# The expert activation beside attention: tanh on ScalarE and three small VectorE operations in place of the gelu table

### What is the reference?

```python
def peer_ffn(h, w_q, subkeys, u_tab, v_tab):
    ...
        gate = jax.nn.softmax(top_s, axis=-1)
        u = u_tab[eidx]
        v = v_tab[eidx]
        act = jax.nn.gelu(jnp.einsum("chkd,cd->chk", u, hc).astype(jnp.float32))
        return jnp.einsum("chk,chkd->cd", (gate * act).astype(v.dtype), v)
```

### What was edited?

For the groups beside attention (q < AT_MERGE, 51 per layer) the dots are turned into d + 0.044715 d^3 on VectorE right after they are formed; ScalarE takes the tanh of that; VectorE multiplies the dots by half the gate ahead of the wait for the tanh, and then by (1 + tanh). The other groups keep the gelu.

```diff
+GELU_CUBE, GELU_SCALE = 0.044715, 0.7978845608028654
...
-                act.activation(gel[:, c:c + w], dots[:, c:c + w], ACT.Gelu_apprx_tanh).then_inc(u_act.sem, 1)
+                if q < AT_MERGE:
+                    act.activation(gel[:, c:c + w], gel[:, c:c + w], ACT.Tanh, scale=GELU_SCALE).then_inc(u_act.sem, 1)
+                else:
+                    act.activation(gel[:, c:c + w], dots[:, c:c + w], ACT.Gelu_apprx_tanh).then_inc(u_act.sem, 1)
...
+                    if q < AT_MERGE:
+                        c, w = g.slots[0] % (2 * SLOTS), len(g.slots)
+                        dot, inner = dots[:, c:c + w], gel[:, c:c + w]
+                        v.drain()
+                        v.scalar_tensor_tensor(out=inner, in0=dot, scalar=GELU_CUBE, in1=dot, op0=ALU.mult, op1=ALU.mult)
+                        v.drain()
+                        v.scalar_tensor_tensor(out=inner, in0=inner, scalar=1.0, in1=dot, op0=ALU.add, op1=ALU.mult)
                     v.drain().then_inc(u_done.sem, 1)
...
-                    v.wait_ge(u_act.sem, u_act.at(l, q + 1))
-                    v.tensor_tensor(out=wgt[:, c:c + w], in0=gel[:, c:c + w], in1=GT[:, n:n + w], op=ALU.mult)
+                    if q < AT_MERGE:
+                        dot = dots[:, c:c + w]
+                        v.scalar_tensor_tensor(out=dot, in0=dot, scalar=0.5, in1=GT[:, n:n + w], op0=ALU.mult, op1=ALU.mult)
+                        v.drain()
+                        v.wait_ge(u_act.sem, u_act.at(l, q + 1))
+                        v.scalar_tensor_tensor(out=wgt[:, c:c + w], in0=gel[:, c:c + w], scalar=1.0, in1=dot, op0=ALU.add,
+                                               op1=ALU.mult)
+                    else:
+                        v.wait_ge(u_act.sem, u_act.at(l, q + 1))
+                        v.tensor_tensor(out=wgt[:, c:c + w], in0=gel[:, c:c + w], in1=GT[:, n:n + w], op=ALU.mult)
                     v.drain().then_inc(wgt_ok.sem, 1)
```

### Where does the old version spend its time?

One profiled execution on the slowest core, in us unless ns is written; L12 is line 12 of the kernel. 1 busy time (PEld: TensorE's weight loads), 2 busy tenths in 40 slices (PEclk: granted clock), 3 DMA queues, 4 the chain that ended last, 5 costly groups with the idle time before them and its releaser, 6 DMA issues.

```text
span 5496.6 us, 45496 instructions
## 1 busy us (share of the span) xinstructions
PE 4441.6 (81%) x14068; PEld 2505.9 (46%) x14068; DVE 3522.8 (64%) x7774; ACT 1226.4 (22%) x3034; POOL 1522.8 (28%) x1290
## 2 busy tenths in 40 slices
PE   7989999989978666666689799898998776666665
PEld 5846864445544222222268488544555432222222
DVE  1932177755568888886638312887556688888765
ACT  1132147621121111111111311665111211111111
POOL 0000013222323444445400000232223234444453
PEclk9989999999989888888899899999999998888887
DMA  4133458778887999999921334687788789999997
GB/s 166 58 132 133 143 199 311 285 279 301 315 305 300 422 421 421 421 418 422 386 98 54 121 121 140 247 314 269 281 300 336 275 347 421 421 421 421 417 421 299
DMA packets 227571, 1589.38 MB, mean 289 GB/s; under 512 B 26112, under 2 KB 28416, under 8 KB 47872
## 3 DMA queue, kind: packets, MB, share of 16 engines
q0 software_dynamic: 184320, 1342.26, 61.8%
q1 hardware_dynamic: 43008, 244.21, 12.4%
HBM read 1581.66 MB, written 4.72 MB: 289 GB/s over the span
## 4 chain that ended last, share of the span: by engine, by line
PE 45%; DMA 27%; DVE 17%; ACT 4%; issue 4%; DVEq 2%; POOL 1%; SPq 0%; POOLq 0%; ACTq 0%
DMA B<-tables,R 17%; PE ps L533 10%; PE ps L523 10%; DMA A<-tables,R 6%; PE ps L675 5%; PE ps L540 5%; DVE B L1551 4%; PE ps L580 4%; PE ps L661 3%; DVE A L1585 2%; DMA H<-tables,R 2%; PE ps L553 2%; PE ps L738 1%; DVE H L1551 1%; DMA B<-ws 1%
## 5 line engine op out<-in xcount | busy, mean ns | idle before, releaser
L523 PE MATMUL ps<-B,R 128*128 128x512 f32 x2344 | 1285.0, 696 | 430.3 <-ACT R L962 430.0
L489 POOL DMA_INDIRECT B<-tables,R x794 | 927.7, 1168 | 2189.5 <-PE ps L523 1057.8
L1551 DVE SCALAR_TENSOR_TENSOR B<-B,M 128x1024 f32<-128x1024 f32 x794 | 955.8, 1223 | 286.3 <-DMA B<-tables,R 268.3
L523 PEld LDWEIGHTS ps<-B,R 128*128 128x128 f32 x2344 | 504.2, 223 | 1131.8 <-issue 600.1
L533 PE MATMUL ps<-H,B 128*128 128x384 f32 (+1 forms) x2048 | 578.0, 436 | 18.2 <-DMA B<-ws 17.3
L523 PE MATMUL ps<-A,R 128*128 128x512 f32 x712 | 402.9, 712 | 193.0 <-ACT R L962 193.0
L523 PE MATMUL ps<-H,R 128*128 128x512 f32 x712 | 405.7, 699 | 180.3 <-ACT R L962 180.3
L489 POOL DMA_INDIRECT A<-tables,R x274 | 328.8, 1200 | 581.4 <-PE ps L523 342.1
L533 PEld LDWEIGHTS ps<-H,B 128*128 128x128 f32 x2048 | 391.3, 191 | 203.9 <-issue 37.1
L956 ACT ACTIVATE T<-T 128x2 f32<-128x2 f32 (+1 forms) x448 | 91.8, 205 | 1631.9 <-DVEq L1553 1630.3
L962 ACT ACTIVATE R<-cs,A 128x128 f32<-128x128 f32 x954 | 327.7, 393 | 539.8 <-DVEq L1574 537.3
(11 more groups left out here) (237 smaller groups left out, 4923.9 us busy)
## 6 DMA issues: line engine op xcount, KB each, us to landing
B<-ws SPq DMA_DIRECT2D x120, 1024.0 KB, 5.1
B<-ws SPq DMA_DIRECT2D x128, 768.0 KB, 4.3
B<-tables,R POOLq DMA_INDIRECT x794, 16.9
A<-tables,R POOLq DMA_INDIRECT x274, 16.8
R<-tabs SPq DMA_DIRECT2D x2, 2176.0 KB, 14.6
H<-tables,R POOLq DMA_INDIRECT x196, 16.2
x<-xin SPq DMA_DIRECT2D x1, 2560.0 KB, 9.3
y<-M SPq DMA_DIRECT2D x1, 2560.0 KB, 7.9
```

The lines of the kernel that those rows point to most:

```text
L489: pool.indirect_dma_start(out=ring[s], out_offset=None, in_=tables[:, :], in_offset=bass.IndirectOffsetOnAxis(ap=EI[:, n:n + 1], axis=0),) ...
L523: mm = pe.matmul(ps[:, bk + c, :], diag[PE_AT[n] % DIAGS], v_row[:, c * 512:(c + 1) * 512], start=(n % SLOTS == 0), stop=(PE_AT[n] + 1 == ...
L1551: v.scalar_tensor_tensor(out=u_row, in0=u_row, scalar=1.0, in1=h2[:, g.tile, :], op0=ALU.mult, op1=ALU.mult, accum_out=dots[:, o:o + 1])
```

### How long did it take before?

| | us |
|---|---|
| median of 3 runs | 5499.03 (5487.23 to 5500.65) |
| the profiled execution | 5498.36 |
| its span | 5496.6 |
| busy: TensorE / VectorE / ScalarE | 4441.6 / 3522.8 / 1226.4 |
| L956, 448 gelus on ScalarE | 91.8 busy, 205 ns each |
| L1573, idle of VectorE ahead of the 448 multiplications | 265.4, of it 258.5 ended by L956 |
| beside attention in the second layer, 3440 to 3825 us | VectorE 305.61, ScalarE 251.00 busy |

### What was predicted before the run?

The prediction took VectorE to set the pace beside attention: +51 us in steps with selection, near zero in the others, -20 to -25 given back by waits, net about +28 us, so 5527 us, range 5500 to 5555.

### Faster or slower?

Run time went up by 0.88%.

The kernel became slower: 5547.6 us, median of 4 runs (5543.99 to 5552.27), against 5495.26 us (5487.23 to 5500.65) before; the recorded ratio is 1.0088, 95% interval 1.0071 to 1.0104 (the two medians alone give 1.0095).

A forecast was written before the change was run, and what follows sets the result against it.

The forecast's parts named there:

- VectorE sets the pace beside attention: Stage beside attention, expert slots interleaved with softmax units: VectorE sets the pace, busy 308.9 of 390 us.
- The loads go, and little of them was on the path: ScalarE beside attention: some 200 table loads, about 250 us, should go, but little of that is on the path.
- The other way that the prediction named: Beside attention: loads hold up more, VectorE's idle beyond gaps, some 85 us, vanishes against 76 us added; near 5480; faster 0.08.
- The added operations at 0.75 us a group: VectorE beside attention: three added 128x2 operations with a drain each cost an estimated 0.75 us a step.
- 51 us in the steps that carry a piece of the expert selection, near zero in the others: Beside attention: 68 steps with selection add 51 us; 34 others gain about 0.4 to 1 us, pay 0.75 each.
- 20 to 25 us given back by the waits for rows and at the heads of the tiles: Both layers: slower steps give gathers more time, returning half of roughly 40 us of row and tile-head waits, -20 to -25.
- The stages behind it pass the delay on: Merge and gather stages behind the stage beside attention: they pass on its delay of about 28 us net.

### Why was the prediction right, and where its sizes were off?

The forecast was a slower kernel, 5527 us, in a range of 5500 to 5555; measured were 5547.6 us, slower by 0.88%. The main cause is VectorE's three small operations: with them alone added and the gelu kept the kernel took 5553.86 us, 1.0100 times the time before, and with the tanh alone and no VectorE operation it took 5483.96 us, 0.9966 times. The mechanism was right, its size was not: the forecast counted 28 us on top of 5499.03, and the measured median lies 48.6 us above that. The range was wide enough to take this in.

**VectorE sets the pace beside attention.** Right. VectorE is the engine whose added work shows up in the time: in the stretches beside attention, both layers together, its busy time rose by 43.6 us and the stretches by 33.6, while ScalarE's busy time fell by 247 us.

**The loads go, and little of them was on the path.** Right. 192 loads, 246 us of ScalarE, disappeared, and with the tanh in place of the gelu and nothing else changed the stretches beside attention shortened by only 17.5 us. VectorE had waited 9.1 and 10.0 us in the two layers for the gelu; the rest of the loads held it up little, since they ran while it did its dot products and its selection. The other way that the prediction named, to a faster kernel, was that VectorE's idle time would take up the added work; its idle time there fell by 10 us of 144.7.

**The added operations at 0.75 us a group.** Right, a little high: 0.16 us each with gaps of about 0.07 us, 0.70 us a group. With one of the three left out the kernel took 5523.45 us. The Trainium skill's advice on VectorE is to keep the count of operations small ("VectorE: DVE Perf Modes", Rules for kernel authors); these numbers agree with it.

**51 us in the steps that carry a piece of the expert selection, near zero in the others.** The split was right. A step runs from one gate product to the next. The 51 us were 68 steps at 0.75 us; there were 66, at 0.70 us, or 46 us. These steps became only 33.6 us longer, as waits of 12.3 us went in them: 7.6 for gathered rows and 4.7 for the gelu, which the prediction, from one row without a wait, had put at nothing there. The other steps became 0.2 us shorter: the operations fill the time for which VectorE had waited for the gelu. The tanh without the operations made them 18.4 us shorter, the operations took 18.2 back.

**20 to 25 us given back by the waits for rows and at the heads of the tiles.** Mis-sized. In both layers the waits for gathered rows fell by 12.3 us (33.7 to 21.4), and VectorE's waits for TensorE at the heads of the tiles by 3.2 (21.2 to 18.0; one of 1.8 us was added elsewhere). This term and the one before were both too large, and their errors partly cancel: net +28 us was forecast, and beside attention the kernel lost 33.6.

**The stages behind it pass the delay on.** This is the step that failed in size, since they were taken to add nothing of their own. The profiled execution grew by 45.6 us, 12 more than the stretches beside attention. 8.7 of these appeared in the first part of the second layer, in which nothing was changed: there TensorE's granted clock was 0.59 over 40 us instead of 0.92. With the change in the first layer alone that part was slow as well (588.1 us against 580.9), with it in the second alone it was not (578.0); why the clock falls there stays open. Another 5.7 us came in the long gather stretch behind the first layer's attention, and 2.5 us were won back behind the second's. That stretch took 1652 to 1661 us in seven kernels, the longest in one whose first layer was unchanged, so nothing shows these 5.7 us to be the change's.

### What carries over to other kernels?

Price what leaves an engine by the wait that it ends on the engine that sets the pace, not by the busy time it frees: 246 us of table loads were worth 18 us here, because VectorE waited 19 us for ScalarE's result. Tiny operations on the pacing engine are not free unless a wait is there to take them: here one on 2 elements per partition took 0.16 us and one on 16 took 0.17; sort the steps of the loop into those with such a wait and those without before adding up. And the gain and the cost of two parts of a change need not add: the wait that one part removes may be what would have hidden the other.

### What was not expected of the hardware?

The first part of the second layer ran at two speeds. Four kernels with the operations in the first layer took 587.0 to 589.6 us for it, with a granted clock of 0.59 to 0.63 over 40 us; three without them took 578.0 to 580.9 us, at 0.91 to 0.92. In the 38 us just before, the kernels with and without looked alike in the rows: TensorE was busy 27.80 us at a clock of 0.68 after, and 28.14 us at 0.68 before. The granted clock lies between the two levels of 1.2 and 2.4 GHz (0.5 and 1), so the slow kernels spent more of those 40 us at the lower one. One trace of each kernel was taken. What tips the clock stays open; the start of the layer alone doesn't order the cases (2774.28 us slow, 2775.17 not).

A switch of ScalarE's table showed as the load and nothing more. With the gelu kept and VectorE's operations added, ScalarE's timeline in a step without selection:

```profile
925.53 0.68 ACT L1101 COPY A<-ps 128x640 f32<-128x640 f32 x1
926.22 1.28 ACT L957 ACT_TABLE_LOAD   x1
927.52 0.20 ACT L957 ACTIVATE T<-T 128x2 f32<-128x2 f32 x1
```

From the start of the load to the activation it is 1.30 us, and of the 234 loads of this trace 193 are followed by the next instruction within 0.02 us. The Trainium skill ("ScalarE: Activation LUTs", What ACT_TABLE_LOAD costs) states 1283 ns for the load, which agrees, and a drain of about 1380 ns beside it, of which these rows show nothing; the measurement decides. By its 2.66 us a switch, 192 loads would have been an estimated 511 us of ScalarE; 246 us of busy time went.
